# A decoder layer on eight cores: scale columns on TensorE, bias rows inside the first tiles, head 0's scores inside the last projection tiles

**Profiler page.** How to read it: one execution, slowest core, us unless ns; L and a number is a source line. 1 busy time by engine, 2 the same in 40 slices (tenths; PEclk the granted TensorE clock), 3 DMA queues, 4 the chain that set the end, 5 groups by cost and what they waited for, 6 DMA issues and landing times. The chain is left out here.

```text
span 831.4 us, 10493 instructions; the slowest of 8 cores (805.5 to 831.4 us)
## 1 busy us (share of the span) xinstructions
PE 790.6 (95%) x3972; PEld 639.3 (77%) x3972; DVE 518.3 (62%) x931; ACT 319.3 (38%) x501; POOL 53.1 (6%) x73
## 2 busy tenths in 40 slices
PE   4999999999999999999999869999998999999998
PEld 1888887888878888887788435655687899999996
DVE  3897586556786568775211468777858755544554
ACT  4745133222242222541100155567656544444441
POOL 0000202000020000300000000000221000000000
PEclk9987888889999999999999989999999999999999
DMA  8781855343446342530272599989644576566511
GB/s 249 247 285 63 265 163 181 123 136 99 145 136 194 103 139 89 168 112 25 76 197 63 141 287 262 277 262 272 247 146 152 156 224 182 199 203 203 193 61 51
DMA packets 89224, 140.80 MB, mean 169 GB/s; under 512 B 5588, under 2 KB 57893, under 8 KB 87077
## 3 DMA queue, kind: packets, MB, share of 16 engines
q1 hardware_dynamic: 80288, 108.03, 42.2%
q0 software_dynamic: 8640, 31.46, 11.9%
q10 hardware_dynamic: 246, 0.64, 0.3%
HBM read 121.03 MB, written 19.08 MB: 169 GB/s over the span
## 5 line engine op out<-in xcount | busy, mean ns | idle before, releaser
L1035 PE MATMUL ps_p<-w_hi,h_hi 128*128 128x512 f32 x544 | 227.8, 419 | 1.8 <-DVE done L826 1.5
L1035 PE MATMUL ps_p<-w_hi,h_lo 128*128 128x512 f32 x544 | 221.7, 407 | 0.0
L1035 PE MATMUL ps_p<-w_lo,h_hi 128*128 128x512 f32 x544 | 221.3, 407 | 0.0
L1035 PEld LDWEIGHTS ps_p<-w_hi,h_hi 128*128 128x128 f32 x544 | 113.2, 208 | 23.2 <-DVE done L826 2.3
L1035 PEld LDWEIGHTS ps_p<-w_hi,h_lo 128*128 128x128 f32 x544 | 112.7, 207 | 21.7
L1035 PEld LDWEIGHTS ps_p<-w_lo,h_hi 128*128 128x128 f32 x544 | 113.1, 208 | 20.4 <-issue 0.8
L618 ACT ACTIVATE ps_p<-kn 128x512 f32<-128x512 f32 x36 | 21.7, 602 | 155.1 <-DVE kn L826 155.1
L1930 DVE TENSOR_TENSOR w_lo<-w_raw,w_hi 128x2048 fp32r<-128x2048 f32 x16 | 36.7, 2294 | 70.9 <-ACT w_hi L1898 70.9
L1346 ACT ACTIVATE sc<-sc,low 128x2048 f32<-128x2048 f32 (+1 forms) x32 | 50.5, 1584 | 70.7 <-DVE low L1434 70.7
L1970 PE MATMUL ps_h<-h_hi,w_hi 128*128 128x256 f32 x256 | 71.8, 280 | 1.2 <-PEq L1623 1.2
L826 DVE SCALAR_TENSOR_TENSOR kn<-ps_p,root,shift_b 128x512 f32<-128x512 f32 x36 | 27.0, 750 | 72.7 <-PE ps_q L1071 63.5
(11 more groups left out here) (203 smaller groups left out, 1178.1 us busy)
## 6 DMA issues: line engine op xcount, KB each, us to landing
w_raw<-in_mlp_w SPq DMA_DIRECT2D x32, 1024.0 KB, 7.0
ada_late<-in_w_ada POOLq DMA_DIRECT2D x16, 1024.0 KB, 6.0
bias<-bias_row SPq DMA_DIRECT2D x8, 2048.0 KB, 14.6
ada_early<-in_w_ada SPq DMA_DIRECT2D x8, 1024.0 KB, 13.3
k_t<-done SPq DMA_DIRECT2D x32, 256.0 KB, 2.4
k_keys<-k_t SPq DMA_DIRECT2D x32, 256.0 KB, 6.8
v_keys<-v SPq DMA_DIRECT2D x32, 256.0 KB, 9.4
v<-done SPq DMA_DIRECT2D x25, 256.0 KB, 2.5
```

The costliest lines, as they stand in the source:

```text
L1035: mm = nc.tensor.matmul(ps[u.n % 4][:], h[:, half, d, tokens], w[:, d], start=(d == 0 and k == 0), stop=(d == DB - 1 and k == 2))
```

**Timings so far.**

| what | before |
|---|---|
| time, median of 3 runs (lowest to highest) | 851.29 us (849.78 to 854.91) |
| time of the profiled execution | 833.17 us |
| span of its slowest core, core 0 (all cores) | 831.4 us (805.5 to 831.4) |
| mean granted clock, core 0 (all cores) | 0.956 (0.956 to 0.995) |
| busy TensorE / VectorE / ScalarE / GpSimd | 790.6 / 518.3 / 319.3 / 53.1 us |
| TensorE busy from 470 to 485 us, granted clock | 8.34 of 15 us, 0.89 |
| TensorE busy from 485 to 500 us, granted clock | 13.02 of 15 us, 0.88 |
| TensorE busy from 500 to 580 us, granted clock | 77.53 of 80 us, 1.00 |
| mean busy share of the DMA engines from 500 to 580 us | 0.91 |
| packets under 2 KB / under 8 KB / all | 57,893 / 87,077 / 89,224 |

**Reference program.**

```python
mod = jnp.einsum('bd,ldk->lbk', jax.nn.silu(c), w_ada) + b_ada[:, None, :]
shift1, scale1, gate1, shift2, scale2, gate2 = jnp.split(mod[i], 6, axis=-1)
h = modulate(rms_norm(x, norm_mix[i]), shift1, scale1)     # h * (1 + scale) + shift
# differential_attention
q, k, v = jnp.split(h @ w_qkv, 3, axis=-1)
q = rms_norm(q.reshape(B, S, DA_HEADS, 2, DA_HEAD_DIM), q_gain) * (DA_HEAD_DIM ** -0.5)
k = rms_norm(k.reshape(B, S, DA_HEADS, 2, DA_HEAD_DIM), k_gain)
...
s = jnp.einsum('bqhmd,bkhmd->bhmqk', q[:, q0:kv_len], k[:, :kv_len]).astype(jnp.float32)
bias = rel_bias[t5_bucket(dist)].reshape(bq, kv_len, DA_HEADS, 2).transpose(2, 3, 0, 1)
s = jnp.where(dist >= 0, s + bias.astype(jnp.float32), NEG_INF)
p = jax.nn.softmax(s, axis=-1)
p = p[:, :, 0] - lam * p[:, :, 1]
outs.append(jnp.einsum('bhqk,bkhe->bqhe', p.astype(v.dtype), v[:, :kv_len]))
...
o = rms_norm(o, sub_gain) * (1.0 - lambda_init)
x = x + gate1[:, None, :] * (o @ w_o)
h = modulate(rms_norm(x, norm_mlp[i]), shift2, scale2)
x = x + gate2[:, None, :] * squared_relu_mlp(h, mlp_w1[i], mlp_w2[i])
```

**Modification.** The scale columns' first half is loaded in four parts and multiplied by silu(c) on TensorE as each part lands; VectorE's sum for it is gone. The one-hot table is loaded later, and the six bias rows stand in TensorE's list between block 3 and block 4 of the first four units, and in ScalarE's list after the first four splits. Scores, bias additions and exponentials of head 0 stand in the last seven value units of `project`. Keys, queries and bias of head 1 and the values of head 0 are loaded there too, in memory that the projection has finished reading. Keys and values of a head are read in one transfer each, in rows of 8 KB, where four transfers with rows of 2 KB did it; each has one semaphore. The dummy products ahead of the attention are gone.

```diff
+    def place_within_high(self, ctx):
+
+
+        _, bias1, k1 = (ctx.enter_context(self.nc.sbuf_tensor(*t)) for t in (
+            ("o_all_place", [P, HEADS, OWN], F32), ("bias1", [P, 2, S], F32), ("k_keys1", [P, S], F32)))
+        self.bias.append(bias1)
+        self.k.append(k1)
...
+    def place_within_low(self, ctx):
+
+
+        self.sc, _, self.v, self.p = (ctx.enter_context(self.nc.sbuf_tensor(*t)) for t in (
+            ("sc", [P, 2, 2, S + HALF], F32), ("low_end", [P, S], F32), ("v_keys", [P, 2, KB, P], F32),
+            ("p", [P, KB, OWN], F32)))
...
-    def load_k(self, sp, scr, h, c):
-        at = slice(c * BANK, (c + 1) * BANK)
-        sp.dma_start(self.k[h % 2][:, at], scr.k[h][:, at]).then_inc(self.k_in[h % 2][c], 16)
+    def load_k(self, sp, scr, h):
+        sp.dma_start(self.k[h % 2][:], scr.k[h]).then_inc(self.k_in[h % 2], 16)
...
+    def values_of(self, h):
+
+        return self.v[:, (h + 1) % 2]
+
+    def load_v(self, sp, scr, h):
+        sp.dma_start(self.values_of(h), scr.v[h]).then_inc(self.v_in[h % 2], 16)
+
+    def scores(self, pe, n):
+
+        h, i = divmod(n, SCORES)
+        tile, c = CH[i]
+        if i == 0:
+            pe.wait_ge(self.q_in[h % 2], 16 * (h // 2 + 1))
+            pe.wait_ge(self.k_in[h % 2], 16 * (h // 2 + 1))
+        if n >= 2:
+            pe.wait_ge(self.add_ok, 2 * (n - 1))
+        cols = slice(tile * P, (tile + 1) * P)
+        keys = slice(c * BANK, (c + 1) * BANK)
+        for m in range(2):
+            at = slice(m * HD, (m + 1) * HD)
+            mm = self.nc.tensor.matmul(self.ps_s[n % 2][:, m], self.q[at, h % 2, cols], self.k[h % 2][at, keys],
+                                       start=True, stop=True)
+        mm.then_inc(self.s_mm, 1)
...
+    def add_bias(self, dve, keep, n, m):
+
+        h, i = divmod(n, SCORES)
+        tile, c = CH[i]
+        if m == 1:
+            dve.wait_ge(self.s_mm, n + 1)
+            if i == 0:
...
+    def exponential(self, act, keep, h, tile, m):
+
+        i1 = T1 if tile else SCORES
+        act.wait_ge(self.add_ok, 2 * (h * SCORES + i1))
+        s = self.sc[:, h % 2, m, 0:S] if tile else self.sc[:, h % 2, m, S:S + HALF]
+        total = keep.den1[:, h % 2, tile:tile + 1] if m else keep.dens[:, tile, h:h + 1]
+        self.nc.scalar.activation(s, s, ACT.Exp, bias=keep.low[:, h % 2, m, i1 - 1:i1], scale=-1.0,
+                                  accum_out=total).then_inc(self.exp_ok, 1)
...
-    HAND_ON = units[-8].n
+    HAND_ON = LAST_V + 5
+    GATES_ON = LAST_V + 8
+    SECOND_ON = LAST_V + 10
+    SCORES_AFTER = LAST_V + 9
+    HALF_READ = LAST_V + HALF // P
...
+        with ExitStack() as first_use:
+            ps_t = [pb(f"ps_q{i}", [P, BANK], of=first_use) for i in range(2)]
+            ps_b = pb("ps_b", [P, BANK], of=first_use)
+            ps_mod = pb("ps_mod", [P, 6 * DB], of=first_use)
+        shared.ps_s = [pb(f"ps_s{i}", [P, 2, BANK]) for i in range(2)]
...
+            return ps[u.n] if u.n < 4 else ps_t[1] if u.n == 4 else ps[(u.n - 1) % 4]
...
+                def load_first():
+
+                    at = slice(EARLY_COLUMN[0], EARLY_COLUMN[0] + BANK)
+                    for part in range(FIRST_PARTS):
+                        n, b = divmod(part * PART, HB)
+                        sp.dma_start(ada[:, n, b:b + PART], ada_v[:, part * PART:(part + 1) * PART, at]
+                                     ).then_inc(first_in[part], 16)
...
-                    if n >= ADA_BUFS:
-                        sp.wait_ge(acc_ok, DB * ((n - ADA_BUFS) // 2) + HB * (half + 1))
+                    if n in (ADA_BUFS, ADA_BUFS + 1):
+                        sp.wait_ge(part_mm, (half + 1) * FIRST_PARTS // 2)
+                    elif n > ADA_BUFS:
+                        sp.wait_ge(acc_ok, HB * (half + 1))
...
+                def second_head():
+
+                    sp.wait_ge(unit_mm, HALF_READ)
+                    shared.load_k(sp, scr, 1)
+                    shared.load_q(sp, scr, 1)
+                    shared.load_bias(sp, scr, 1)
+                    shared.load_v(sp, scr, 0)
 
                 with nc.allow_non_contiguous_dma(reason="a column of a small vector"):
                     sp.dma_start(ccol[:, 0, :], ins["c"][0].rearrange("(b p) -> p b", p=P)).then_inc(c_in, 16)
                 for half in range(2):
-                    load_ada(2 * half)
-                    load_ada(2 * half + 1)
+                    if half:
+                        sp.dma_start(hot[:], ins["buckets"]).then_inc(hot_in, 16)
+                        load_ada(2)
+                        load_ada(3)
+                    else:
+                        load_first()
...
@@ -491,6 +613,9 @@
                         store(units[u.n - 2])
                     if u.n == HAND_ON:
                         hand_on()
+                    if u.n == SECOND_ON:
+                        second_head()
+                    if u.n == GATES_ON:
                         sp.wait_ge(exp_a, 3)
...
-                act.dma_start(hot[:], ins["buckets"]).then_inc(hot_in, 16)
                 act.wait_ge(const_ok, 1)
                 act.wait_ge(c_in, 16)
                 nc.scalar.activation(ccol[:, 1, :], ccol[:, 0, :], ACT.Exp, scale=-1.0).then_inc(exp_a, 1)
                 load_small()
+                for d in range(HB):
+                    scaled_hi(0, d)
+                    split(0, d)
+                x_squares(0, 0)
                 act.wait_ge(hot_in, 16)
                 for n in range(2):
                     round_hot(n)
@@ -645,17 +773,13 @@
                         round_hot(n + 2)
                 act.wait_ge(row_ok, ROWS)
                 act.dma_start(scr.bias_row, row[:]).then_inc(row_out, 16)
-                for half in range(2):
-                    for d in range(half * HB, (half + 1) * HB):
-                        scaled_hi(0, d)
-                        split(0, d)
-                    if half == 0:
-                        for n in range(2):
-                            act.wait_ge(x_in[n], 16)
-                            x_squares(0, n)
-                act.wait_ge(row_out, 16)
+                for d in range(HB, DB):
...
                 for d in range(DB):
                     scaled_hi(1, d)
+                act.wait_ge(row_out, 16)
...
+                    if u.n == SCORES_AFTER + T1:
+                        for m in (1, 0):
+                            shared.exponential(act, keep, 0, 1, m)
+                    if u.n == units[-1].n:
+                        for m in (1, 0):
+                            shared.exponential(act, keep, 0, 0, m)
...
-                dve.wait_ge(first_d, 3)
-                sum_early(0)
...
+                    if 0 <= u.n - SCORES_AFTER < SCORES:
+                        for m in (1, 0):
+                            shared.add_bias(dve, keep, u.n - SCORES_AFTER, m)
...
+                def first_columns(part):
+
+                    pe.wait_ge(first_in[part], 16)
+                    for b in range(part * PART, (part + 1) * PART):
+                        for j in range(EJ):
+                            mm = nc.tensor.matmul(ps_b[:, j:j + 1], ada[:, b // HB, b % HB, j * P:(j + 1) * P],
+                                                  keep.c_silu[:, b:b + 1], start=False, stop=(b == DB - 1 and j == EJ - 1))
+                    mm.then_inc(part_mm, 1)
...
+                    if u.n == 4:
+                        pe.wait_ge(row_ok, ROWS)
+                    elif before.n < PEND:
...
-                pe.wait_ge(first_d, 6)
-                for n in range(ROWS):
-                    bias_row(n)
-                pe.wait_ge(ident_ok, 4)
-                pe.wait_ge(small_in, 16 * SMALL)
-                nc.tensor.transpose(ps_vec[:, 0:VECTORS], vectors[:], keep.ident[0:VECTORS, 0:VECTORS]).then_inc(vec_mm, 1)
-                early_columns(0)
+                nc.tensor.matmul(ps_b[:, 0:EJ], keep.ones[:], shift_w[:, 0:EJ], start=True, stop=False)
+                pe.wait_ge(first_d, 3)
+                for part in range(FIRST_PARTS):
+                    if part == FIRST_PARTS - 1:
+                        pe.wait_ge(ident_ok, 4)
+                        pe.wait_ge(small_in, 16 * SMALL)
+                        nc.tensor.transpose(ps_vec[:, 0:VECTORS], vectors[:], keep.ident[0:VECTORS, 0:VECTORS]
+                                            ).then_inc(vec_mm, 1)
+                    first_columns(part)
+                pe.wait_ge(part_mm, FIRST_PARTS)
+                pe.sem_inc(mod_mm, 1)
                 pe.wait_ge(mod_d, 1)
-                pe.wait_ge(row_ok, ROWS)
                 keep_busy(nc, keep, ps_t[0][:, 0:P], 8)
                 for d in range(DB):
                     if d == HB - 1:
                         early_columns(1)
+                    if d == HB:
+                        pe.wait_ge(first_d, 6)
+                        for n in range(ROWS):
+                            bias_row(n)
                     pe.wait_ge(hlo_ok, d + 1)
...
```

(101 more changed lines are left out.)

159 lines of the change are left out of this document (65 added, 94 removed).

**After the run.** New time over old: 1.0165, so slower.

The changed kernel is slower: the ratio of its time to that of the kernel before, each executed 20 times, is 1.0165, with a 95% interval of 1.0134 to 1.0196. The kernel before took 833.31, 834.61 and 835.75 us in the executions that the ratio rests on, the changed one 845.72 to 852.9 us in twelve. In many executions one die, or a pair of its cores, runs at a lower clock and sets the time: so the medians over all 20 (852.53 and 849.55 us) and the 851.29 us of the table before aren't compared, and where an experiment has nearly only such executions, the slowest of cores 0 to 3, whose clock was the higher one, is given beside its time.

A forecast was written before the change was run, and what follows sets the result against it. TensorE, busy for 95% of the span, was taken to bound the kernel. From 851.3 us, minus 8 and 3 at the seam, plus 7 at the start, gave 847.3; predicted 847.5 us, range 838 to 857.

The forecast's parts named there:

- a gain at the seam of 11 us: Between projection and attention: 8 us from head 1's earlier first addition, perhaps 3 from a warmer clock and easier transfer queue.
- a loss at the start of 7: Before the first tiles and in the first blocks: block five's split begins near 41 us, not 33.86, 7 us late.
- The seam, a gain of 8 us and perhaps 3 behind it: Between projection and attention: head 1's first bias addition runs at about 474.5 us, 8 us earlier, with perhaps 3 more.
- the 6.8 us forecast for head 0's scores in the last tiles: End of the projection: head 0's six score steps, 1.13 us each, lengthen the last tiles by 6.8 us to 471.3.
- the 3 us behind the seam: After the projection: a warmer clock and an easier transfer queue add perhaps 3 us of gain.
- The prediction's condition: Last projection tiles: head 0's scores are cheap there only if stores and transfers don't hold up VectorE.
- Columns on TensorE, a gain of 1.5 us: At the start: columns formed on TensorE skip the VectorE sum that ends at 17.8 us, gaining about 1.5 us.
- Rows between the fourth and fifth block, a loss of 7 us: At the start: bias rows, paced by ScalarE, last 6.5 us from near 34.4, making block five's split 7 us late.
- the strongest other way named in the prediction: The start loses 12 us through cold TensorE and late splits, the seam gives back only 7: 856 us; no separate chance.
- An easier transfer queue behind the seam: After the projection: an easier transfer queue, together with a warmer clock, adds perhaps 3 us of gain.

**Why the prediction missed.**

The prediction said 847.5 us against 851.29, no change within 1%, with a gain at the seam of 11 us and a loss at the start of 7. The kernel became 1.65% slower, and in the profiled executions 13.8 us longer. The main cause is two losses that outweigh the gain. The start lost 14.4 us, since ScalarE works through all six bias rows before block five's high part and TensorE stands meanwhile. The end of the attention lost 10.0 us, since the output weights are issued 17 us later, behind a transfer that waits. With the start and the order of the output weights both put back, the rest of the change ran in 827.34 us against 840.96 for the kernel before on the same chip, 1.6% faster, or 1.3% by the slowest of cores 0 to 3 (811.7 against 822.5), whose clock was the higher one. That the changed kernel's 845.72 to 852.9 us lie beside the 847.5 said is luck: the sum started from 851.29 us, where the executions of the kernel before that compare took 833.31 to 835.75.

**The seam, a gain of 8 us and perhaps 3 behind it: held.** The bias, keys and queries of head 1 are in place when the projection ends. Its first bias addition follows 3.1 us after the projection's last product, where it had been 18.1. The projection grew by 7.9 us, close to the 6.8 us forecast for head 0's scores in the last tiles; a part of it is the clock, since core 0 spent 174 us at 0.81 of full clock and 156 before, and in another execution, with 153 us there, the projection grew by 5.2. Projection and attention together went from 543.0 to 531.4 us, a gain of 11.7, and the kernel with both losses put back won 13.6 us, or 10.8 on cores 0 to 3. How much of the 3 us behind the seam a warmer clock or an easier queue gave isn't shown. The prediction's condition, that nothing holds up VectorE in these tiles, was met closely enough: it stood 6.07 us for a store of values once and TensorE went on.

**Columns on TensorE, a gain of 1.5 us: wrong in sign.** The prediction took away VectorE's sum and put no price on the passes that replace it. There are 64 products of one column, each with its own 128 by 128 weights, and they took 0.22 us apiece, 13.9 us in all from 8.85 us on. The columns were ready at 22.7 us and not at 19.7, and the first tile product came 3.2 us later. With the columns alone put back on VectorE the first product came 4 us earlier and cores 0 to 3 ended 4 us earlier; the slowest core gained only 0.6 us of it, as the core that was then the slowest spent 174 us at 0.81 of full clock and not 153. So this step is the smaller part of the start's loss.

**Rows between the fourth and fifth block, a loss of 7 us: the right mechanism, too small.** ScalarE was their pace, as the prediction said. From the end of block four at 39.8 us they took 6.7, near the forecast of 6.5. But the prediction stopped its count at the beginning of block five's split. The issue of the rows' store and the split itself, high part on ScalarE and low part on VectorE, took TensorE's wait to 49.17 us. The stretch of blocks one to four grew by 9.5 us. It also put the beginning of the rows at 34.4 us, by the second column sum on VectorE, where TensorE's own late start and four blocks of products set it, at 39.8. The granted clock fell to 0.50 at 43.1 us and stayed there until 53.3, where it had been 0.81, and blocks five to eight took 1.7 us more. Together 3.2 + 9.5 + 1.7 is the start's 14.4. In the strongest other way named in the prediction a cold TensorE and late splits cost 12 us at the start: that half of it is what happened, somewhat worse; its other half, a seam that gives back only 7, isn't. The kernel with the old start and the rest of the change ran 13.8 us faster than the one with the new start, the output weights being early in both.

**An easier transfer queue behind the seam: the step that failed.** The packets did become fewer and the busy share of the DMA engines between 500 and 600 us fell from 0.86 to 0.79. But the change also moved the last head's values ahead of the output weights in SyncE's list, and made their issue wait for all of head 5's value products. No term of the sum stood for it. The weights behind them went out at 593.7 us and not at 576.7, 0.4 us after the values. The Trainium skill, DMA: Bandwidth & Descriptors, in the section "Anatomy of one DMA — SWDGE (gpsimd) path", says that "any semaphore wait happens on the issuing sequencer before dispatch"; the trace agrees, with 16.02 us for the two value transfers in the issue list, one of them waiting, and the weights' first issue right at its end. ScalarE then waited 12.8 us to round the weights, and TensorE 8.5 us for a copy that stood behind this rounding. From the last score to the output projection it took 31.4 us on core 0 and not 21.4. With the order of these two transfers alone put back, it took 21.4 us in all eight cores and the time was 841.10 us, level with 840.96 before. The forecast sum was 4 us less, and the profiled executions show 13.8 us more. Of these 17.8 us, 10.0 are the output weights, 7.4 the start's size, 1.1 the last stage, and the seam gives back 0.7.

**Not the clock, for the time of the slowest core.** All eight cores of the changed kernel ran at 0.81 of full clock for 150 to 177 us, where four cores of the kernel before had done so for 156 to 161 us and four not at all. The four that had been spared grew most, from 805.5 to 814.3 us to 837.9 to 843.2. But the slowest core was one at 0.81 both times, for 156 us before and 174 after; 18 us at 0.81 in place of full clock are an estimate of 3.4 us. On another chip closing the two waits gave back 13.8 and 10.5 us, and 12.4 and 11.0 on the slowest of the four cores with the higher clock, which is near the 14.4 and 10.0 of the stages. What sets which cores run at 0.81, and whether the change itself brought the other four there, stays open.

**What to carry to other kernels.**

Whoever moves a transfer, or joins several waits of it into one, should read what stands behind it in the issuing engine's list: here the weights behind a waiting transfer cost 10 us, on an engine that the profile doesn't even count as busy. Small work moved "into" a stream of products is free only if none of the engines that feed the stream has to do it first; count up to the next product that can run, through every engine of the chain, and not up to the first engine that is free. And one-column products with fresh weights took as long here as the loads of their weights kept TensorE busy (14.00 and 13.97 us): count them, times the duration that a row shows.

**What the runs showed of the hardware.**

**One-column products at the start took longer than later ones at a lower granted clock.** In the changed kernel 48 passes took 10.37 us from 8.85 us on, 0.22 each, where the granted clock reads 1.00, as the windows view of this kernel from 8 to 23 us shows:

```profile
8.00:23.00 15.00, 14.00 (x66) 13.97 (x66) 0.29 (x2) 0.00 (x0) 0.00 (x0) 1.00 1.01 329
```

The weight loads (the second busy time, 13.97 us) fill the stretch like the products do. Eight passes of the same shape took 1.23 us at 35.34 us, 0.15 each, at a granted clock of 0.81. The rows' products of 33 by 512 went the same way, 0.62 us at 18 us in one kernel and 0.43 at 40 in another, and 0.63 us was also what 128 by 512 products took at a granted clock of 0.50 after the wait. In the kernel with the rows ahead of the tiles and the columns on TensorE, a 128 by 512 product took 0.63 us at 37.42 us and 0.39 to 0.40 from 38.23 us on, and its trace has the first event of the clock at 38.2 us. So the durations at the start are those of TensorE's lower level (1.2 GHz), though the record reads 1.00. The Trainium skill, TensorE: Matmul & The Clock Gate, in the section "Seeing it yourself", warns that the clock's events in a trace have been "observed to be unreliable"; the rows here agree. The durations are the safer reading.

**The clock of 0.81 came core by core in pairs.** In the kernel before, cores 0 and 1 and cores 6 and 7 spent 156 to 161 us at 0.81 of full clock, the other four none. In the changed kernel all eight spent 150 to 177 us there; in the kernel with both losses put back, on the other chip, the pairs spent 50, 37, 106 and 137 us. The same section of the Trainium skill states that a limiter takes "the whole die" to 13/16 once three of its cores run dense products. The level agrees (0.81), the extent doesn't: two cores of each die were spared, and the measurement decides.

**8 KB rows saved time at the issue; at the landing it went both ways.** A value transfer of 1 MB in one piece took 0.32 us to issue and landed in 6.3 us in the median; each of the four of 256 KB had taken 0.44 us to issue and landed in 9.4. For the keys it was 0.44 us and 8.4 in one piece, 0.43 and 6.8 for each quarter. What these times were worth to the kernel wasn't run.
